# Expert blocks: tokens and hidden rows transposed on VectorE, two gather buffers, and weight reloads without a wait for earlier loads

## The chip, the cores and the metric

The kernel runs on one core of one Trainium2 chip. The metric is the device time of one execution in microseconds, lower is better.

## The reference

One transformer block on 1024 tokens of width 1024, all in float32: a modulated layer norm, a mixer (a gated linear recurrence of 4 heads beside a windowed attention of 8 heads), a residual and norm, and then a mixture of experts with a last residual and norm. The change lies in the mixture. Each token chooses 2 of 32 experts within one of 4 groups; for a block of tokens `x` of expert `e` the reference computes

```python
def expert_block(args):
    xblk, e = args
    hid = jax.nn.silu(xblk @ w1[e]) * (xblk @ w3[e])
    return hid @ w2[e]
```

with `w1`, `w3` of 1024 x 512 and `w2` of 512 x 1024 for each expert, 2 MB each. The two rows of a token are weighted and summed.

## The kernel before

Everything is written out by engine, with semaphores by hand. The mixer comes first, then the router, which fills tables: the experts' order, the number of blocks of each (`nblki`), the running end (`bendi`) and the tokens of each slot (`slot_tok`). A block is 32 slots (`BLK`) of one expert. The 2048 token rows make 78 blocks over 32 experts, an even number by padding. The order of the experts is set by their sizes and the list `AHEAD`, made by hand; only the first three are fixed.

**Weights.** There are three sets of buffers (`SETS`), each with `W1`, `W3` and `W2` of 16 KB in each of the 128 partitions. SyncE (SP) loads them. The first three experts' nine loads are issued before the loop. After them `load_expert` (L375) reads the expert of place `p` and the last block of the expert that held the set, waits for the gate and up load ahead to land (L378), waits until PE is done with gate and up of that last block (L379), issues `W1` and `W3` (`load_gate_up`, L348), waits for its own `W1` (L381) and for the down product (L382), and issues `W2` (`load_down`, L353). Each partition takes four pieces of 4 KB from memory, for `W1` and `W3` two neighbouring rows of the matrix four times, for `W2` one row four times.

**Tokens.** GpSimd (POOL) copies the 128 row numbers of a block (32 tokens, each as four quarters of 1 KB) into `pick` and issues an indirect DMA into the single buffer `xg` (L431 to L449): partition `q*32+r` then holds quarter `q` of token `r`. It waits for PE's transpose of the buffer before the next one.

**PE** (L1550) takes the blocks of an expert in a hardware loop. Gate and up come in two halves of the hidden width, each half 64 logical products (8 slices of the contraction, four column groups of the array, which hold gate and up of two slices of 128), each group giving 32 rows in one quarter of a bank of PSUM. A float32 product is two instructions, so a block has 128 of 128 columns here. Between them PE transposes the first hidden half (`transpose_hidden`, L1544) with the identity. Then 32 instructions of 256 columns make the down product; ahead of the last sixteen PE transposes the second hidden half and, once the gather has landed, the next block's tokens (`transpose_tokens`, L1534).

**ACT** applies Silu to each half (L691), copies the transposed tokens to `xT` (`evac_block`, L674), waits for the scaled rows and issues the store of 128 KB to `y_d` (L694), whose pieces are 1 KB (a quarter of a row). **DVE** multiplies Silu and up (L1164), copies the transposed hidden half (L1166), waits for the down product and for the store of two blocks ago, which read the same one of the two buffers `yo` (L1168), and scales the rows (L1169). PE waits for the previous block's scaling (`y_scaled`, L1572) before it writes the bank of the down product.

After the loop each token's two rows are gathered from `y_d`, combined, normed and stored.

## Time and profile before

| | us |
|---|---|
| Median of 3 runs | 1463.39 (1462.26 to 1466.12) |
| The profiled execution | 1468.26 |
| Its span, first to last instruction | 1466.4 |
| Mean granted clock of TensorE, share of full | 0.928 |
| Busy: PE | 1256.2 (86%) |
| Busy: PE weight loads | 810.1 (55%) |
| Busy: DVE | 626.6 (43%) |
| Busy: ACT | 285.0 (19%) |
| Busy: POOL | 133.7 (9%) |
| DMA, mean | 205 GB/s |

All further numbers are of the profiled execution, in us from the start of its span. Engines are PE (TensorE's products), PEld (its weight loads, which overlap PE), DVE, ACT, POOL and SP; a letter q behind an engine is its own sequencer, which issues DMAs. L1567 is line 1567 of the kernel. In DMA rows q1 is the queue that SP fills, q10 ACT's and q0 POOL's; a share is of all 16 DMA engines, so one engine that is busy throughout is 6.25%. An arrow `<-` names what a wait ended with, or the input of an operation. "area" and "ring" are the two large buffers in SBUF from which all tiles here are cut.

### The profile page before, as it was taken

To read this page: it belongs to the slowest core of one execution; us is meant where nothing else is said; L and a number is where in the kernel's file an instruction comes from. 1 tells how busy PE (TensorE), PEld (TensorE's weight loads), DVE (VectorE), ACT (ScalarE), POOL (GpSimd) and SP (SyncE) were. 2 spreads that over 40 slices of the span, in tenths; PEclk is the share of its full clock that TensorE was granted. 3 is DMA by queue.
4 is the path that set the end of the run, shared out by engine and by line. 5 is a ranking of instruction groups with operands and counts; after the bars stand their busy time and mean duration, and the time that the engine had idled before them with its cause. 6 is when DMAs were issued, how large, how long until landed. Compare 5 with 4: busy or idle time off the path is not lost.

```text
span 1466.4 us, 36613 instructions
## 1 busy us (share of the span) xinstructions
PE 1256.2 (86%) x15588; PEld 810.1 (55%) x15589; DVE 626.6 (43%) x1476; ACT 285.0 (19%) x624; POOL 133.7 (9%) x206
## 2 busy tenths in 40 slices
PE   5899999989999997899938889888786888888763
PEld 3445455535555555455526667666565666666531
DVE  4565576606666666278871111111111111121137
ACT  1200122224444442012111111111010111111112
POOL 0000100000000000000001111111110111111144
PEclk9998999989999996799959999999997998999977
DMA  9955600020000022321294686899999999969963
GB/s 322 335 173 203 230 0 0 16 100 1 1 1 0 1 58 115 105 77 67 94 385 177 240 337 253 325 362 366 361 350 341 371 348 366 364 238 361 361 238 137
DMA packets 98969, 299.96 MB, mean 205 GB/s; under 512 B 8762, under 2 KB 20186, under 8 KB 98796
## 3 DMA queue, kind: packets, MB, share of 16 engines
q1 hardware_dynamic: 72784, 250.62, 45.7%
q10 hardware_dynamic: 18428, 23.69, 4.7%
q0 software_dynamic: 7712, 25.05, 4.6%
q8 instruction: 29, 0.48, 0.1%
q14 instruction: 16, 0.13, 0.0%
HBM read 275.20 MB, written 24.13 MB: 204 GB/s over the span
## 4 chain that ended last, share of the span: by engine, by line
PE 49%; DMA 35%; DVE 9%; issue 3%; ACT 2%; SPq 1%; ACTq 1%; POOL 0%; POOLq 0%; DVEq 0%
DMA ring<-in_w 19%; PE ps L1294 13%; PE ps L1501 8%; DMA area<-in_w 8%; DMA area<-n_d,pick 6%; PE ps L1567 4%; PE ps L1426 4%; PE ps L1370 3%; PE ps L1582 2%; PE ps L1321 2%; PE ps L1260 1%; PE ps L1347 1%; PE ps L1537 1%; PE ps L1429 1%; PE ps L1404 1%
## 5 line engine op out<-in xcount | busy, mean ns | idle before, releaser
L1294 PE MATMUL ps<-hx,ring 128*128 128x512 f32 x544 | 260.5, 618 | 5.0 <-DVE hx L829 4.2
L1567 PE MATMUL ps<-ring,area 128*32 128x128 f32 x6400 | 211.5, 288 | 31.9 <-DMA ring<-in_w 24.2
L1567 PEld LDWEIGHTS ps<-ring,area 128*32 128x32 f32 x6400 | 188.7, 116 | 49.9 <-issue 41.7
L1164 DVE TENSOR_TENSOR area<-area,ps 64x128 f32<-64x128 f32 x156 | 45.5, 292 | 279.2 <-ACT area L691 279.2
L1294 PEld LDWEIGHTS ps<-hx,ring 128*128 128x128 f32 x544 | 100.6, 197 | 107.9 <-issue 107.0
L1567 PE MATMUL ps<-area 128*32 128x128 f32 x3584 | 115.2, 283 | 6.5 <-issue 3.9
L691 ACT ACTIVATE area<-ps 64x128 f32<-64x128 f32 x156 | 42.0, 269 | 396.9 <-PE ps L1567 396.9
L1501 PE MATMUL ps<-ring 128*128 128x512 f32 x256 | 115.3, 606 | 2.9 <-DVE ring L942 2.9
L1567 PEld LDWEIGHTS ps<-area 128*32 128x32 f32 x3584 | 102.3, 114 | 16.7 <-issue 11.9
L1582 PE MATMUL ps<-ring,area 128*32 128x256 f32 x1600 | 106.5, 384 | 1.7 <-DMA ring<-in_w 1.6
L1169 DVE TENSOR_TENSOR area<-ps,area 128x256 f32<-128x256 f32 x78 | 33.1, 425 | 163.1 <-PE ps L1582 163.1
L1537 PE MATMUL ps<-cf,area 128*128 128x128 f32 x158 | 39.0, 329 | 64.1 <-DMA area<-n_d,pick 64.1
L1370 PEld LDWEIGHTS ps<-area 128*128 128x128 f32 x448 | 62.5, 208 | 44.8 <-DVE area L897 24.7
L1501 PEld LDWEIGHTS ps<-ring 128*128 128x128 f32 x256 | 48.7, 194 | 61.2 <-issue 56.7
L432 POOL DMA_INDIRECT area<-n_d,pick x79 | 76.5, 969 | 60.3 <-POOL pick L446 60.0
L1370 PE MATMUL ps<-area 128*128 128x64 f32 (+1 forms) x448 | 64.5, 292 | 14.1 <-DVE area L897 10.9
L1166 DVE COPY area<-ps 128x64 f32<-128x64 f32 x156 | 35.0, 224 | 79.9 <-PE ps L1547 79.9
L677 ACT ACTIVATE area<-ps 128x256 f32<-128x256 f32 x79 | 30.3, 383 | 179.7 <-PE ps L1537 179.7
L1537 PEld LDWEIGHTS ps<-cf,area 128*128 128x128 f32 x158 | 25.0, 207 | 71.9 <-issue 70.2
L1582 PE MATMUL ps<-area 128*32 128x256 f32 x896 | 61.3, 391 | 2.5 <-DMA area<-in_w 2.5
L1426 PE MATMUL ps<-ring,hx 128*128 128x512 f32 x128 | 61.8, 627 | 0.0
L1582 PEld LDWEIGHTS ps<-ring,area 128*32 128x32 f32 x1600 | 45.6, 109 | 26.0 <-DMA ring<-in_w 2.7
(265 smaller groups left out, 1392.6 us busy)
## 6 DMA issues: line engine op xcount, KB each, us to landing
ring<-in_w SPq DMA_DIRECT2D x66, 2048.0 KB, 14.6
area<-in_w SPq DMA_DIRECT2D x30, 2048.0 KB, 13.3
ring<-in_ada_w SPq DMA_DIRECT2D x12, 2048.0 KB, 10.1
ring<-in_w_in SPq DMA_DIRECT2D x5, 2048.0 KB, 10.3
y_d<-area ACTq DMA_DIRECT2D x78, 128.0 KB
y_d<-area POOLq DMA_DIRECT2D x8, 512.0 KB, 12.9
area<-in_x ACTq DMA_DIRECT2D x8, 512.0 KB, 4.1
n_d<-area ACTq DMA_DIRECT2D x8, 512.0 KB, 2.9
```

The source lines that it names most:

```text
L432: nc.gpsimd.indirect_dma_start(out=xg, out_offset=None, in_=n2_d, in_offset=bass.IndirectOffsetOnAxis(ap=pick[:, 0:1], axis=0)).then_inc(x ...
L691: nc.scalar.activation(sl[2 * BLK:P, half * P:(half + 1) * P], bank(2 + half)[0:2 * BLK, 0:P], ACT.Silu).then_inc(silu_out, 1)
L1164: V.tensor_tensor(hid[2 * BLK:P, f], sl[2 * BLK:P, f], bank(2 + half)[2 * BLK:P, 0:P], ALU.mult).then_inc(hid_ready[half], 1)
L1166: V.tensor_copy(hidT[:, half * 2 * BLK:(half + 1) * 2 * BLK], bank(4 + half)[:, 0:2 * BLK]).then_inc(ht_evac[half], 1)
L1169: V.tensor_tensor(yo[s], bank(6)[:, 0:QW], gt2, ALU.mult).then_inc(y_scaled, 1)
L1294: last = M(bank(z % 2), lhsT=stationary[:, k], rhs=hT[:, k, half * HALF:(half + 1) * HALF], start=(k == 0), stop=(k == KD - 1))
L1370: last = M(bank(4 + s % 2)[:, i * n:(i + 1) * n], lhsT=a[:, i * P:(i + 1) * P], rhs=rhs, start=True, stop=True)
L1426: M(bank(i % 2), lhsT=hT[:, k, i * P:(i + 1) * P], rhs=view("hi")[:, k, :], start=(k == 0), stop=(k == KD - 1))
L1501: last = M(bank(2 * (t % 2) + half), lhsT=mixT[:, m, t * P:(t + 1) * P], rhs=wo[m // 4][:, m % 4, half * HALF:(half + 1) * HALF], start=(m ...
L1537: last = nc.tensor.transpose(bank(0)[:, c * P:(c + 1) * P], v[:, c, :], ident)
L1567: last = M(bank(2 + half)[g * BLK:(g + 1) * BLK, 0:P], lhsT=x_k, rhs=(w1v, w3v)[g // 2][:, k, f], start=(k == 0), stop=(k == KD - 1))
L1582: last = M(bank(6)[q * BLK:(q + 1) * BLK, 0:QW], lhsT=hidT[:, k * BLK:(k + 1) * BLK], rhs=w2v[:, k, q * QW:(q + 1) * QW], start=(k == 0), ...
```

## The change

Tokens and hidden rows are transposed by DVE in blocks of 32 x 32, which is enough because a block has 32 tokens; the contraction of a slice then runs over 32 columns in each of four groups of rows, and the host lays `w1`, `w3` and `w2` out to match, so that each partition's 16 KB lie in one piece. DVE's order in a block is: product and transpose of the first half, the same of the second, the transpose of the next block's tokens, the scaling. PE makes gate in full, then up in full, then down, and transposes nothing. ACT makes one Silu of 128 partitions by 128 columns and no copy. Tokens are gathered into two buffers: the gather for the block after next is issued once the tokens of a buffer are transposed. SP issues `W1` and `W3` when gate and up of the set's last block are done, and `W2` when its down product is, without the waits of L378 and L381. The nine first loads have the new layout too. The semaphores are renamed to match.

```diff
@@ -152,9 +152,8 @@
         cut[0] = tables0
-        xg, xT, sl, hid = (part(QW) for _ in range(4))
-        yo = [part(QW) for _ in range(2)]
-        hidT = part(4 * BLK)
+        xT, sl, hid, hidT = part(QW), part(P), part(P), part(P)
+        xg, yo = [part(QW) for _ in range(2)], [part(QW) for _ in range(2)]
         g2, b2 = part(D), part(D)
@@ -211,7 +210,7 @@
         slot_tok = sb("slot_tok", [P, MAX_BLOCKS + 2], i32)
-        pick = sb("pick", [P, 1], i32)
+        pick = sb("pick", [P, 2], i32)
...
@@ -347,12 +345,10 @@
                 for W, src, arrived_in in ((W1[b], w1, w1_in[b]), (W3[b], w3, w3_in[b])):
-                    sp.dma_start(W.rearrange("p (q r) -> p q r", q=Q4),
-                                 src[0][e].rearrange("o (q p c) f -> (o p) q (c f)", q=Q4, p=P)).then_inc(arrived_in, 16)
+                    sp.dma_start(W, src[e].rearrange("o p w -> (o p) w")).then_inc(arrived_in, 16)
             def load_down(b, e):
-                sp.dma_start(W2[b].rearrange("p (k f) -> p k f", k=4),
-                             w2[0][e].rearrange("o (k p) f -> (o p) k f", p=P)).then_inc(w2_in[b], 16)
+                sp.dma_start(W2[b], w2[e].rearrange("o p w -> (o p) w")).then_inc(w2_in[b], 16)
@@ -365,28 +361,25 @@
                     sp.wait_ge(signal, value)
-                sp.dma_start(dst.rearrange("p (q r) -> p q r", q=Q4),
-                             src[0][2:3].rearrange("o (q p c) f -> (o p) q (c f)", q=Q4, p=P)).then_inc(arrived_in, 16)
+                sp.dma_start(dst, src[2]).then_inc(arrived_in, 16)
             sp.wait_ge(rt_done, NT)
             load_down(2, slice(2, 3))
             sp.wait_ge(plan_ready, 1)
             sp.wait_ge(order_ready, 1)
-            def load_expert(b, p, turn):
+            def load_expert(b, p):
                 e = sp.value_load(orderi[0:1, bass.ds(p, 1)], min_val=0, max_val=NE - 1)
                 last = sp.value_load(bendi[0:1, bass.ds(p - SETS, 1)], min_val=1, max_val=MAX_BLOCKS)
-                sp.wait_ge(w3_in[b - 1], turn * 16 + (16 if b else 0))
-                sp.wait_ge(gu_done[1], last)
+                sp.wait_ge(up_done, last)
                 load_gate_up(b, bass.ds(e, 1))
-                sp.wait_ge(w1_in[b], turn * 16 + 16)
                 sp.wait_ge(y_done, last)
                 load_down(b, bass.ds(e, 1))
             with sp.Fori(1, NE // SETS) as i:
                 for b in range(SETS):
-                    load_expert(b, i * SETS + b, i)
+                    load_expert(b, i * SETS + b)
             for p in range(NE // SETS * SETS, NE):
-                load_expert(p % SETS, p, p // SETS)
+                load_expert(p % SETS, p)
@@ -428,25 +421,27 @@
-            def gather():
+            def gather(s):
                 nc.gpsimd.indirect_dma_start(
-                    out=xg, out_offset=None, in_=n2_d,
-                    in_offset=bass.IndirectOffsetOnAxis(ap=pick[:, 0:1], axis=0)).then_inc(xg_in, 16)
+                    out=xg[s], out_offset=None, in_=n2_d,
+                    in_offset=bass.IndirectOffsetOnAxis(ap=pick[:, s:s + 1], axis=0)).then_inc(xg_in[s], 16)
             pool.wait_ge(plan_ready, 1)
-            total = pool.value_load(bendi[0:1, NE - 1:NE], min_val=1, max_val=MAX_BLOCKS)
+            pairs = pool.value_load(paired[0:1, 3:4], min_val=1, max_val=MAX_BLOCKS // 2)
             picks = pool.alloc_register("picks")
             pool.reg_mov(picks, 2)
             pool.wait_ge(table_ready, 1)
-            nc.gpsimd.tensor_copy(pick[:], slot_tok[:, 0:1]).then_inc(pick_ready, 1)
+            nc.gpsimd.tensor_copy(pick[:], slot_tok[:, 0:2]).then_inc(pick_ready, 1)
             pool.wait_ge(pick_ready, 1)
-            gather()
-            with pool.Fori(0, total) as j:
-                pool.wait_ge(xg_t, j + 1)
-                nc.gpsimd.tensor_copy(pick[:], slot_tok[:, bass.ds(j + 1, 1)]).then_inc(pick_ready, 1)
-                pool.wait_ge(pick_ready, picks)
-                pool.reg_add(picks, picks, 1)
-                gather()
+            for s in range(2):
+                gather(s)
+            with pool.Fori(0, pairs) as j:
+                for s in range(2):
+                    pool.wait_ge(xT_ready, j * 2 + s + 1)
+                    nc.gpsimd.tensor_copy(pick[:, s:s + 1], slot_tok[:, bass.ds(j * 2 + s + 2, 1)]).then_inc(pick_ready, 1)
+                    pool.wait_ge(pick_ready, picks)
+                    pool.reg_add(picks, picks, 1)
+                    gather(s)
@@ -671,25 +666,17 @@
-            def evac_block(count):
-                act.wait_ge(xg_t, count)
-                nc.scalar.activation(xT, bank(0)[:, 0:QW], ACT.Copy).then_inc(xT_evac, 1)
             nc.scalar.preload_act_table(ACT.Silu)
             act.wait_ge(table_ready, 1)
             act.wait_ge(order_ready, 1)
             for dst, src in ((g2, ln2_g), (b2, ln2_b)):
                 act.dma_start(dst, src.broadcast_to([P, D])).then_inc(tail_rows, 16)
-            evac_block(1)
             act.wait_ge(plan_ready, 1)
             pairs = act.value_load(paired[0:1, 3:4], min_val=1, max_val=MAX_BLOCKS // 2)
             with act.Fori(0, pairs) as j:
                 for s in range(2):
-                    for half in range(2):
-                        act.wait_ge(gu_done[half], j * 2 + s + 1)
-                        nc.scalar.activation(sl[2 * BLK:P, half * P:(half + 1) * P], bank(2 + half)[0:2 * BLK, 0:P], ACT.Silu).then_inc(silu_out, 1)
-                    evac_block(j * 2 + s + 2)
+                    act.wait_ge(gate_done, j * 2 + s + 1)
+                    nc.scalar.activation(sl, bank(2)[:, 0:P], ACT.Silu).then_inc(silu_out, 1)
                     act.wait_ge(y_scaled, j * 2 + s + 2)
@@ -1156,14 +1143,19 @@
                 dve.sem_inc(y_out[s], 16)
+            dve.wait_ge(xg_in[0], 16)
+            V.transpose(xT, xg[0]).then_inc(xT_ready, 1)
             with dve.Fori(0, pairs) as j:
                 for s in range(2):
+                    dve.wait_ge(silu_out, j * 2 + s + 1)
+                    dve.wait_ge(up_done, j * 2 + s + 1)
                     for half in range(2):
-                        f = slice(half * P, (half + 1) * P)
-                        dve.wait_ge(silu_out, j * 4 + 2 * s + half + 1)
-                        V.tensor_tensor(hid[2 * BLK:P, f], sl[2 * BLK:P, f], bank(2 + half)[2 * BLK:P, 0:P], ALU.mult).then_inc(hid_ready[half], 1)
-                        dve.wait_ge(ht_done, j * 4 + 2 * s + half + 1)
-                        V.tensor_copy(hidT[:, half * 2 * BLK:(half + 1) * 2 * BLK], bank(4 + half)[:, 0:2 * BLK]).then_inc(ht_evac[half], 1)
+                        f = slice(half * 2 * BLK, (half + 1) * 2 * BLK)
+                        V.tensor_tensor(hid[:, f], sl[:, f], bank(3)[:, f], ALU.mult).then_inc(hid_ready, 1)
+                        dve.wait_ge(hid_ready, j * 4 + s * 2 + half + 1)
+                        V.transpose(hidT[:, f], hid[:, f]).then_inc(hidT_ready, 1)
+                    dve.wait_ge(xg_in[1 - s], j * 16 + 16 + 16 * s)
+                    V.transpose(xT, xg[1 - s]).then_inc(xT_ready, 1)
                     dve.wait_ge(y_done, j * 2 + s + 1)
...
@@ -1525,59 +1517,30 @@
             blocks = pe.alloc_register("blocks")
-            arrivals = pe.alloc_register("arrivals")
-            gated = [pe.alloc_register(f"gated{half}") for half in range(2)]
-            for counter in (blocks, *gated):
-                pe.reg_mov(counter, 1)
-            pe.reg_mov(arrivals, 32)
-            def transpose_tokens():
-                v = xg.rearrange("p (m c) -> p c m", c=2)
-                for c in range(2):
-                    last = nc.tensor.transpose(bank(0)[:, c * P:(c + 1) * P], v[:, c, :], ident)
-                last.then_inc(xg_t, 1)
-            pe.wait_ge(table_ready, 1)
-            pe.wait_ge(xg_in, 16)
-            transpose_tokens()
-            def transpose_hidden(half):
-                pe.wait_ge(hid_ready[half], gated[half])
-                pe.reg_add(gated[half], gated[half], 1)
-                nc.tensor.transpose(bank(4 + half)[:, 0:2 * BLK], hid[2 * BLK:P, half * P:(half + 1) * P],
-                                    ident[2 * BLK:P, 2 * BLK:P]).then_inc(ht_done, 1)
+            halves_done = pe.alloc_register("halves_done")
+            pe.reg_mov(blocks, 1)
+            pe.reg_mov(halves_done, 1)
             def expert(i, b):
                 w1v, w3v = (s[b].rearrange("p (k f) -> p k f", k=KD) for s in (W1, W3))
                 w2v = W2[b].rearrange("p (k f) -> p k f", k=4)
                 own = pe.value_load(nblki[0:1, bass.ds(i * SETS + b, 1)], min_val=1, max_val=MAX_EXPERT)
                 with pe.Fori(0, own):
-                    pe.wait_ge(w1_in[b], i * 16 + 16)
-                    pe.wait_ge(w3_in[b], i * 16 + 16)
-                    pe.wait_ge(xT_evac, blocks)
-                    for half in range(2):
+                    pe.wait_ge(xT_ready, blocks)
+                    for W, arrived_in, o, done in ((w1v, w1_in, bank(2), gate_done), (w3v, w3_in, bank(3), up_done)):
+                        pe.wait_ge(arrived_in[b], i * 16 + 16)
                         for k in range(KD):
-                            if half and k == KD // 2:
-                                transpose_hidden(0)
-                            q, c = k // 2, k % 2
-                            x_k = xT[:, c * P + q * BLK:c * P + (q + 1) * BLK]
                             for g in range(4):
-                                f = slice((2 * half + g % 2) * P, (2 * half + g % 2 + 1) * P)
-                                last = M(bank(2 + half)[g * BLK:(g + 1) * BLK, 0:P], lhsT=x_k, rhs=(w1v, w3v)[g // 2][:, k, f],
-                                         start=(k == 0), stop=(k == KD - 1))
-                        last.then_inc(gu_done[half], 1)
+                                last = M(o[g * BLK:(g + 1) * BLK, 0:P], lhsT=xT[:, k * BLK:(k + 1) * BLK],
+                                         rhs=W[:, k, g * P:(g + 1) * P], start=(k == 0), stop=(k == KD - 1))
+                        last.then_inc(done, 1)
                     pe.wait_ge(w2_in[b], i * 16 + 16)
                     pe.wait_ge(y_scaled, blocks)
                     for k in range(4):
-                        if k == 2:
-                            transpose_hidden(1)
-                            pe.wait_ge(xg_in, arrivals)
-                            pe.reg_add(arrivals, arrivals, 16)
-                            transpose_tokens()
                         if k % 2 == 0:
-                            pe.wait_ge(ht_evac[k // 2], blocks)
+                            pe.wait_ge(hidT_ready, halves_done)
+                            pe.reg_add(halves_done, halves_done, 1)
                         for q in range(Q4):
@@ -1648,8 +1611,11 @@
     for k in ("hg_norm", "attn_sinks", "rel_bias", "ada_w", "ada_b", "ln1_g", "ln1_b", "ln2_g", "ln2_b", "w_group",
-              "b_group", "w_sub", "b_sub", "w1", "w3", "w2"):
+              "b_group", "w_sub", "b_sub"):
         given[k] = np.ascontiguousarray(inputs[k])
+    for k, groups, cols in (("w1", Q4, DE), ("w3", Q4, DE), ("w2", DE // P, D)):
+        w = np.asarray(inputs[k])[0].reshape(NE, groups, -1, BLK, cols)
+        given[k] = np.ascontiguousarray(w.transpose(0, 1, 3, 2, 4).reshape(NE, P, -1))
     given["c_f32"], given["c_masks"], given["c_onehot"] = constants()
```

## Rows read from the trace of the kernel before

**Rows 1.** Timeline of the start of the expert stage: start us, us, what.

```profile
771.12 0.32 PEld L1537 LDWEIGHTS ps<-cf,area 128*128 128x128 f32 x2 [5.96 <-issue]
...
772.60 4.92 PEld L1567 LDWEIGHTS ps<-ring,area 128*32 128x32 f32 x96 [1.16 <-issue]
...
792.11 0.95 SPq L350 DMA_DIRECT2D ring<-in_w  x2
```

**Rows 2.** Lines of DVE: duration ns least/median/most, first and last start us.

```profile
L1092 DVE STREAM_TRANSPOSE area<-area x1: 211/211/211, 753.4 to 753.4; 128x32 f32<-128x32 f32 x1
...
L1166 DVE COPY area<-ps x156: 223/224/226, 778.0 to 1401.4; 128x64 f32<-128x64 f32 x156
...
L1169 DVE TENSOR_TENSOR area<-ps,area x78: 423/425/426, 781.7 to 1402.8; 128x256 f32<-128x256 f32 x78
```

**Rows 3.** Expert stage: us; busy PE, PEld, DVE, ACT, POOL; clock, DMA share, GB/s.

```profile
792.00:1400.00 608.00, 507.87 (x12300) 389.69 (x12289) 109.24 (x375) 68.98 (x225) 86.29 (x150) 0.95 0.88 333
```

**Rows 4.** Waits of SP, 790 to 1400 us: total, times, longest, in us.

```profile
SPq L354 <- DMA ring<-in_w: 205.3, 20, 12.1
SPq L379 <- PE ps L1567: 123.2, 10, 25.6
SPq L354 <- DMA area<-in_w: 91.2, 9, 12.0
SPq L350 <- DMA ring<-in_w: 66.3, 15, 5.1
```

**Rows 5.** Waits of all engines, 790 to 1400 us, same columns.

```profile
DVE area L1169 <- PE ps L1582: 159.2, 75, 3.8
...
PE ps L1537 <- DMA area<-n_d,pick: 58.3, 54, 2.3
...
PE ps L1567 <- DMA ring<-in_w: 24.2, 4, 10.2
```

**Rows 6.** Timeline of one undisturbed block.

```profile
905.22 2.75 PEld L1567 LDWEIGHTS ps<-area 128*32 128x32 f32 x96
...
909.15 0.67 PEld L1582 LDWEIGHTS ps<-area 128*32 128x32 f32 x16
909.26 1.05 PE L1582 MATMUL ps<-area 128*32 128x256 f32 x16
909.51 0.27 ACT L691 ACTIVATE area<-ps 64x128 f32<-64x128 f32 x1 [1.82 <-PE ps L1567]
...
911.55 2.75 PEld L1567 LDWEIGHTS ps<-area 128*32 128x32 f32 x96
```

**Rows 7.** DMA issues of the whole run: KB each, median us to landing.

```profile
ring<-in_w SPq DMA_DIRECT2D x66, 2048.0 KB, 14.6
area<-in_w SPq DMA_DIRECT2D x30, 2048.0 KB, 13.3
...
y_d<-area ACTq DMA_DIRECT2D x78, 128.0 KB
...
area<-n_d,pick POOLq DMA_INDIRECT x79, 5.8
```

**Rows 8.** DMA queues, 1099 to 1100 us: packets, MB, share of 16 engines.

```profile
q1 hardware_dynamic: 96, 0.39, 95.4%
q10 hardware_dynamic: 20, 0.02, 5.8%
```

**Rows 9.** DMA queues, 914.5 to 915.5 us, same columns.

```profile
q10 hardware_dynamic: 88, 0.09, 25.3%
```

**Rows 10.** DMA queues, 67 to 69 us, same columns.

```profile
q0 software_dynamic: 72, 0.74, 86.6%
q1 hardware_dynamic: 68, 0.13, 17.1%
```

**Rows 11.** Timeline of the last row store: issue, and the line that waited.

```profile
1403.42 0.56 ACTq L694 DMA_DIRECT2D y_d<-area  x1
1406.91 0.06 DVE L1175 MEMSET small<- 128x1 f32 x1 [3.66 <-DMA y_d<-area]
```

More of the change, by code:

```diff
@@ L259, in block_kernel @@
         pick_ready = sem("pick_ready")
-        xg_in, xg_t, xT_evac = sem("xg_in"), sem("xg_t"), sem("xT_evac")
-        gu_done = [sem("gu_done0"), sem("gu_done1")]
-        hid_ready, ht_evac = [sem("hid_ready0"), sem("hid_ready1")], [sem("ht_evac0"), sem("ht_evac1")]
-        silu_out, ht_done, y_done, y_scaled = (sem(n) for n in ("silu_out", "ht_done", "y_done", "y_scaled"))
+        xg_in, xT_ready = [sem("xg_in0"), sem("xg_in1")], sem("xT_ready")
+        gate_done, up_done, silu_out, hid_ready, hidT_ready, y_done, y_scaled = (sem(n) for n in (
+            "gate_done", "up_done", "silu_out", "hid_ready", "hidT_ready", "y_done", "y_scaled"))
         y_out = [sem("y_out0"), sem("y_out1")]
@@ L1173, in _ @@
                 dve.wait_ge(y_out[s], pairs * 16 + 16)
-            dve.wait_ge(xg_in, pairs * 32 + 16)
+                dve.wait_ge(xg_in[s], pairs * 16 + 16)
             V.memset(stats[:, 0, 0:1], 0.0).then_inc(blocks_out, 1)
```

## The prediction

> **What bounds the kernel now.** I read the stages first. The expert stage, from the first reload of a weight set at 792.1 us to the last block's scaling at 1402.8 us [rows 1, 2], is 611 us of the span of 1466.4, and nothing outside it changes but its start. In it PE is busy 508 us of 608 and the DMA engines 0.88 of the time [rows 3]: neither is alone the bound. Then SP's waits: 363 us (205.3 + 91.2 + 66.3) and more for earlier loads to land, and only ten waits, 123.2 us, for PE to give a set back [rows 4]. So ten times the weight queue ran dry because PE held all three sets; between these the loads are back to back. Then the waits of the engines: PE waits 58.3 us for the gather of the next tokens, in 54 blocks, and 24.2 us for weights; DVE's scaling of a block's rows (L1169) waits for PE alone, never for the store of two blocks ago [rows 5].
>
> **The change part by part.** The sum is made against the profiled execution, 1468.3 us, of which 1466.4 are its span; that is 4.9 us above the median of 1463.4.
>
> *A block without DMA beside it* takes 911.55 - 905.22 = 6.33 us now: 3.93 to the first down product, of which about 0.2 is a transpose of the hidden half, then 2.4 [rows 6]. Afterwards PE has 3.7 for gate and up; from the last one to the start of the reader 0.36, as ACT starts now; a product of 64 columns, 0.22 by the copy of 64 columns; a block transpose of 64 columns, which I put at 0.24 (32 columns take 0.211) [rows 2]; two hand-overs, 0.2; then 32 down products, 0.67 + 0.9 = 1.6 by what sixteen take. That is 6.3, no change. If the transpose moved a column in twice the time of the copy, each would cost 0.07 more, 5 us over 78 blocks; if it overlapped better, 0.1 less a block: -8 to +5, taken as 0. The second half and the token transpose (0.22 + 0.24 + 0.44) lie under the down products; without that cover they would cost 0.9 a block. Merging ACT's two Silu into one of 128 columns lies under the up products, and dropping ACT's copy of the tokens frees it.
>
> *The start*: tokens transposed at 771.12, first weights in PE at 772.60 [rows 1]. DVE's transpose (0.44) replaces both steps: -0.9.
>
> *The second gather buffer* removes up to 58.3 us. A gather lands 5.8 us after issue [rows 7], and it now has nearly two blocks, 12.6 us, for it. POOL's queue is no longer waited for. What is late next is weights or row stores.
>
> *The SP waits removed* are worth 0. Where they stood, one load was always still in flight, and only the order of work on a full queue changes. If that cover were gone (a queue that drains before the next issue) they would be worth 1.5 us a time, 29 times. What is queued behind them comes earlier, and this makes the backlog ahead of row stores no shorter; POOL's and ACT's queues are not reordered.
>
> *The layout of the weights* is the step that decides. Each partition's row becomes 16 KB in one piece, for all three matrices, where now it is four pieces of 4 KB. There are 66 + 30 loads of 2 MB, 87 of them in the stage, and 78 row stores of 128 KB [rows 7]. In 1 us of a full queue, 96 pieces of 4 KB take 95.4% of 16 engines, 159 ns each; beside them go 20 pieces of the row store, 1 KB and 46 ns each. Alone, that store moves 88 pieces in 1 us at 25.3%, four engines' worth [rows 8, 9]. So the store lives on four engines, and there every 1 KB piece is followed by one weight piece: 4 x 1 us / 20 = 0.2 us = 46 + 159 ns. The early part of the kernel shows that the turn goes by pieces, not by bytes: 72 pieces of 10 KB (385 ns each) and 68 pieces, nearly all of 2 KB, pass in the same 2 us [rows 10]. By the prices of 1, 4 and 10 KB (37.7 ns a KB), 16 KB takes 0.61 us. A row store has 32 pieces on each of its engines. Beside weights it takes 32 x 0.2 = 6.6 us now, and 32 x (0.61 + 0.046) = **21 us** afterwards; plus about 2 us to land (1403.42 to 1406.91 is 3.5 for 1.5 of pieces [rows 11]).
>
> The Trainium skill, "DMA: Bandwidth & Descriptors", section "Queues, rings and completion order", says that an engine goes round its queues a packet at a time, and this trace agrees for the case of one piece a turn.
>
> DVE holds two row buffers and waits for the store of two blocks ago ahead of L1169. Behind that wait stand the next block's product and transposes; ACT's next Silu stands behind it too, and PE's down products wait for y_scaled. So beside weights, after two blocks PE advances by one block in 21 us, not 8.1 (608/75). The engines' work does not grow; what is lost is overlap.
>
> The sum: loads of one set are 24 pieces an engine, 24 x 0.655 = 15.7 us. Sets come back in stretches that end where PE falls behind, ten now, so 87/9.7 = 9 loads a stretch: 47.2 us each, 456 us in all. In a stretch PE does 2 blocks into free buffers and 47.2/21 = 2.25 more, 41 in all. 75 blocks stand in the stage, so 34 are left to run with idle weight queues: 34 x 6.3 = 214. Each stretch ends with 2.0 us of landing and a first block at half clock (96 weight loads take 4.92 us instead of 2.75 after a long idle, +2.2 [rows 1, 6]): 9.7 x 4.2 = 41. Together 711 against 611: **+100**, less 0.9. The bounds: if the stretches fell apart into single sets (2.75 blocks each, 80 in 29), all blocks would hide and the stage would be the four engines' own work, 87 x 8 x 0.61 + 75 x (32 x 0.046 + 2 x 0.17) = 560, with 29 starts of 1.5 us 604: -7. If no free buffer were ever found, 456 + 53 x 6.3 = 790: +179. I take +99, as the ten waits of now are the nearest row for how the stretches fall, and the range 37 to 157 above today for this case. Gathers, 2 pieces an engine, land up to 7 us later in a stretch and can only show where PE is held anyway.
>
> **The rivals.** (1) *The rows do not go out as 16 KB pieces, or large pieces are interleaved*: the largest piece on a hardware queue so far is 4 KB, and the 10 KB ones went by the software queue, which speaks for it; nothing else does. Then the store keeps its 6.6 us, the gather waits go, and the stage is left to the DMA engines: the idle of the weight queue (123.2 us, less the one load, 32 x 0.2 = 6.4 us, that was still under way at each of the ten waits, leaves 59) is what a faster PE can shorten. I take a third to a half of it, -20 to -30, as 4 engines are full for the rest. Time 1440. This ends faster, and it decides from a store under 12.6 us, two blocks. Chance 0.14.
>
> The Trainium skill, "Perfetto Trace Analysis", section "Optimizing DMA Performance", says that large descriptors are what matters where engines are the bound; by it the change is a gain. From rows: 4 x 159 = 636 ns against 611, 8 pieces, 87 loads, 17 us, which is inside this rival.
>
> (2) *Several 1 KB pieces pass in one turn*, up to 4 KB: a store then has 8 turns, 8 x (0.61 + 4 x 0.046) = 6.4 us, and never holds a block; time 1435. The 20 beside 96 speak against it. Chance 0.03.
>
> The Trainium skill has 4096 B as the preferred packet and boundary of a turn ("DMA: Bandwidth & Descriptors", section "SWDGE vs HWDGE vs iDMA"); that is this rival.
>
> (3) *The long store is hidden after all*, stretches falling apart into single sets: 604 to 630 us for the stage, time 1455 to 1482, middle 1470. For it: 78 blocks over 32 experts (96 loads, three each) are 2.4 apiece, under the 2.75 that fit. Against: a one-block expert needs 6.3 us and its loads 15.7, so stretches join. Chance 0.11.
>
> **How the numbers follow.** The likeliest case, chance 0.72: 1463.4 + 99 = 1562, own range 1500 to 1620. The range 1466 to 1622 adds rival 3. A measurement of this kernel tells 0.3%, 4.4 us, from no change. Faster: rivals 1 and 2, 0.17. Same: where rival 3 lies near 1463, 0.04. Slower: 0.79.
>
> **What would show it.** Right: the packets of SP's queue fall by some 37,000 (96 loads, 512 to 128 each); DVE waits for y_d 130 us or more in all, single waits up to 20 us; no PE wait for the gather outside stretches; PE periods near 6.3 us where the weight queue is idle and some 21 where it is full; DMA share of the stage down to 0.7. The block step is wrong if undisturbed periods differ from 6.3 by over 0.1. The whole is wrong if weight packets stay at 4 KB, or if 1 KB pieces come closer than 0.6 us apart on their engines beside 16 KB ones.

## The result and the profile after

The changed kernel takes 1550.95 us (median of 4 runs, 1549.31 to 1555.24), where the kernel before took 1464.76 (4 runs, 1462.26 to 1467.13): a ratio of 1.059, 95% interval 1.056 to 1.062, 86 us slower. The profiled execution took 1555.24 us, with a granted TensorE clock of 0.885 in the mean (0.928 before). Runs that are over 1.5% above the fastest of the same kernel are left out of comparisons.

The page of the kernel after. First the span, the busy time by engine, SP's queue (packets, MB, share of 16 engines) and the last chain by line:

```profile
span 1553.3 us, 35714 instructions
...
PE 1192.2 (77%) x15274; PEld 789.9 (51%) x15275; DVE 635.9 (41%) x1555; ACT 234.4 (15%) x467; POOL 134.7 (9%) x207
...
q1 hardware_dynamic: 35920, 250.62, 40.4%
...
DMA y_d<-area 24%; PE ps L1286 12%; PE ps L1534 10%; PE ps L1545 8%; PE ps L1493 7%; PE ps L1418 4%; PE ps L1362 3%; PE ps L1313 2%; PE ps L1252 1%; PE ps L1339 1%; PE ps L1421 1%; PE ps L1396 1%; DVE area L1156 1%; DVE area L1154 1%; DVE area L1161 1%
```

SP's queue moves the same bytes in 35920 packets instead of 72784, and a quarter of the chain that ended last (24%) now runs through row stores: DVE waits to overwrite a row buffer that a store still reads. Before, DVE's scaling waited for PE alone [rows 5].

The stage by windows (columns as in [rows 3]), whole and for one stretch of back-to-back weight loads:

```profile
792.00:1489.00 697.00, 449.03 (x12075) 372.10 (x12068) 118.74 (x455) 20.80 (x75) 86.27 (x150) 0.85 0.72 290
1114.00:1162.00 48.00, 23.45 (x636) 19.13 (x628) 5.35 (x21) 1.11 (x4) 4.60 (x8) 0.81 0.97 405
```

The DMA share falls from 0.88 to 0.72 although the bytes are the same: the engines are less loaded and the stage is longer. In the second row, 48 us of full queues, PE is busy 23.5 us. There the clock is 0.81, by what the rows further down show: PE has stood for 11.65 us, and its next 32 down products take 3.64 us, where they take 1.93 in an undisturbed block: the lower of the clock's two levels (granted clock 0.50 in these 3.64 us, 1.00 in the undisturbed block), and it costs 1.7 us each time here.

The waits of the stage (us in total, times, longest):

```profile
DVE area L1161 <- DMA y_d<-area: 280.5, 24, 17.2
PE ps L1545 <- DVE area L1156: 246.7, 76, 13.2
...
ACT area L679 <- DVE area L1161: 174.7, 11, 19.9
ACT area L679 <- issue: 166.8, 10, 20.0
```

These are one wait, passed on. DVE stands 280.5 us, in 24 pieces of up to 17.2, for the store of two blocks ago. PE's down products then wait for the hidden transpose that stands behind it on DVE (246.7, of which some 55 are there without the store too: with 4 KB pieces the same wait comes to 55.0), and ACT's next Silu and store stand behind the scaling too (174.7, and the "issue" row 166.8, where ACT's sequencer waited with nothing else to show for it). PE's waits for the gather and for weights [rows 5] are gone altogether. SP waits for PE alone:

```profile
SPq L348 <- PE ps L1534: 464.2, 29, 60.6
SPq L351 <- PE ps L1545: 127.9, 29, 15.8
```

A block without DMA beside it, in the timeline (answers to [rows 6]):

```profile
906.50 3.65 PEld L1534 LDWEIGHTS ps<-area 128*32 128x32 f32 x128
...
910.80 0.24 DVE L1156 STREAM_TRANSPOSE area<-area 128x64 f32<-128x64 f32 x1
...
911.26 1.48 PEld L1545 LDWEIGHTS ps<-area 128*32 128x32 f32 x32 [1.11 <-issue]
911.29 1.93 PE L1545 MATMUL ps<-area 128*32 128x256 f32 x32 [0.87 <-DVE area L1156]
911.36 0.40 DVE L1158 STREAM_TRANSPOSE area<-area 128x256 f32<-128x256 f32 x1
...
912.80 3.65 PEld L1534 LDWEIGHTS ps<-area 128*32 128x32 f32 x128
```

The 128 weight loads of gate and up are 64 products of two instructions each. From one start of gate and up to the next, 912.80 - 906.50 = 6.30 us (6.33 before).

A stretch of nine loads, the same view at another place: row stores (L681), scaling (L1161) and what stands behind them:

```profile
1116.16 0.56 ACTq L681 DMA_DIRECT2D y_d<-area  x1
...
1122.46 0.56 ACTq L681 DMA_DIRECT2D y_d<-area  x1
...
1140.97 0.42 DVE L1161 TENSOR_TENSOR area<-ps,area 128x256 f32<-128x256 f32 x1 [14.05 <-DMA y_d<-area]
1141.56 0.56 ACTq L681 DMA_DIRECT2D y_d<-area  x1
1142.48 0.28 ACT L679 ACTIVATE area<-ps 128x128 f32<-128x128 f32 x1 [18.31 <-issue]
...
1143.54 3.64 PE L1545 MATMUL ps<-ring,area 128*32 128x256 f32 x32 [11.65 <-DVE area L1156]
...
1160.91 0.55 ACTq L681 DMA_DIRECT2D y_d<-area  x1
```

The scaling at 1140.97 had been held 14.05 us. The store that it waited for had been issued at 1116.16, 24.8 us earlier. Silu follows after it, then the down products. Stores leave at 1122.46, 1141.56 and 1160.91: 19.1 and 19.4 us apart. The queues in 10 us of this stretch (packets, MB, share):

```profile
q1 hardware_dynamic: 285, 4.15, 97.3%
q10 hardware_dynamic: 67, 0.06, 1.8%
```

4.15 MB are 253 pieces of 16 KB (the other packets of the row are small ones), and they share 97.3% of 16 engines for 10 us: 160 x 0.973 / 253 = 0.615 us a piece. In the same time 67 packets of the store went through its four engines, one per 10 x 4 / 67 = 0.60 us and engine. The weight queue's 285 packets on 16 engines are 71 on four, so it is **about one store packet for each weight packet**, no more.

The start, and the last scaling of the stage (answers to [rows 1, 2]):

```profile
768.25 0.32 DVE L1125 TENSOR_SCALAR slot_tok<-ps,cf 128x96 int32<-128x96 f32 x1 [2.98 <-PE ps L1513]
...
774.43 0.45 DVE L1147 STREAM_TRANSPOSE area<-area 128x256 f32<-128x256 f32 x1 [4.16 <-DMA area<-n_d,pick]
775.00 5.31 PEld L1534 LDWEIGHTS ps<-ring,area 128*32 128x32 f32 x128 [7.17 <-issue]
...
793.42 0.83 SPq L348 DMA_DIRECT2D ring<-in_w  x2
```

```profile
L1161 DVE TENSOR_TENSOR area<-ps,area x78: 424/424/426, 783.5 to 1489.5; 128x256 f32<-128x256 f32 x78
```

From the first reload to the last scaling, 1489.5 - 793.4 = 696.1 us, where it was 1402.8 - 792.1 = 610.7: +85.4, which is nearly all of the 86.9 us by which the span grew.

### The profile page after: what moved, and what is told of

It reads as the page before. It is cut to its first block, busy times and chain, and to the rows that moved or that the text cites. A ratio compares the mean times of both kernels' runs of the same rounds, so it can differ in the third digit from the quotient of the medians.

```text
span 1553.3 us, 35714 instructions
## 1 busy us (share of the span) xinstructions
PE 1192.2 (77%) x15274; PEld 789.9 (51%) x15275; DVE 635.9 (41%) x1555; ACT 234.4 (15%) x467; POOL 134.7 (9%) x207
## 3 DMA queue, kind: packets, MB, share of 16 engines
q1 hardware_dynamic: 35920, 250.62, 40.4%
q10 hardware_dynamic: 18428, 23.69, 4.6%
## 4 chain that ended last, share of the span: by engine, by line
PE 56%; DMA 26%; DVE 10%; issue 3%; ACT 2%; ACTq 1%; DVEq 0%; POOL 0%; POOLq 0%
DMA y_d<-area 24%; PE ps L1286 12%; PE ps L1534 10%; PE ps L1545 8%; PE ps L1493 7%; PE ps L1418 4%; PE ps L1362 3%; PE ps L1313 2%; PE ps L1252 1%; PE ps L1339 1%; PE ps L1421 1%; PE ps L1396 1%; DVE area L1156 1%; DVE area L1154 1%; DVE area L1161 1%
## 5 line engine op out<-in xcount | busy, mean ns | idle before, releaser
L1545 PE MATMUL ps<-ring,area 128*32 128x256 f32 x1600 | 112.5, 428 | 145.8 <-DVE area L1156 145.8
L1534 PE MATMUL ps<-ring,area 128*32 128x128 f32 x6400 | 190.0, 277 | 7.6 <-DVE area L1147 6.8
L1534 PEld LDWEIGHTS ps<-ring,area 128*32 128x32 f32 x6400 | 182.1, 112 | 19.3 <-issue 15.9
L1161 DVE TENSOR_TENSOR area<-ps,area 128x256 f32<-128x256 f32 x78 | 33.1, 424 | 372.7 <-DMA y_d<-area 280.5
L1545 PEld LDWEIGHTS ps<-ring,area 128*32 128x32 f32 x1600 | 60.5, 120 | 183.3 <-issue 168.6
L1545 PE MATMUL ps<-area 128*32 128x256 f32 x896 | 66.3, 442 | 103.3 <-DVE area L1156 102.7
L679 ACT ACTIVATE area<-ps 128x128 f32<-128x128 f32 x78 | 21.6, 277 | 708.7 <-PE ps L1534 367.2
L1154 DVE TENSOR_TENSOR area<-area,ps 128x64 f32<-128x64 f32 x156 | 31.4, 202 | 214.6 <-PE ps L1534 191.4
L1534 PEld LDWEIGHTS ps<-area 128*32 128x32 f32 x3584 | 108.4, 116 | 6.7 <-issue 5.3
L1534 PE MATMUL ps<-area 128*32 128x128 f32 x3584 | 111.2, 284 | 0.0
L1545 PEld LDWEIGHTS ps<-area 128*32 128x32 f32 x896 | 34.8, 124 | 126.2 <-issue 118.8
L441 POOL COPY pick<-slot_tok 128x1 int32 x78 | 14.2, 182 | 562.7 <-DVE area L1158 559.1
L1252 PE MATMUL ps<-ring,area 128*128 128x512 f32 x64 | 32.1, 659 | 16.0 <-DMA ring<-in_ada_w 16.0
```

The source lines that it names most:

```text
L679: nc.scalar.activation(sl, bank(2)[:, 0:P], ACT.Silu).then_inc(silu_out, 1)
L1154: V.tensor_tensor(hid[:, f], sl[:, f], bank(3)[:, f], ALU.mult).then_inc(hid_ready, 1)
L1161: V.tensor_tensor(yo[s], bank(6)[:, 0:QW], gt2, ALU.mult).then_inc(y_scaled, 1)
L1252: last = M(bank(2 + n % 2), lhsT=cond_wide[:, k, :], rhs=view(f"ada{n}")[:, k, :], start=(k == 0), stop=(k == KD - 1))
L1534: last = M(o[g * BLK:(g + 1) * BLK, 0:P], lhsT=xT[:, k * BLK:(k + 1) * BLK], rhs=W[:, k, g * P:(g + 1) * P], start=(k == 0), stop=(k == KD ...
L1545: last = M(bank(6)[q * BLK:(q + 1) * BLK, 0:QW], lhsT=hidT[:, k * BLK:(k + 1) * BLK], rhs=w2v[:, k, q * QW:(q + 1) * QW], start=(k == 0), ...
```

## The experiments

The first theory is the prediction's: long weight pieces slow the row stores on their four engines until DVE has no free row buffer. Its rivals are that the loss lies in the rest of the change (DVE's longer queue, PE's order), or in the loads that SP issues earlier.

### The change with weights in four pieces of 4 KB (k4), and in two of 8 KB (k8)

Only the layout and the load differ from the kernel after; the figure of `q` is 4 or 2:

```diff
-sp.dma_start(W, src[e].rearrange("o p w -> (o p) w"))
+sp.dma_start(W.rearrange("p (q r) -> p q r", q=4), src[e].rearrange("o q p r -> (o p) q r"))
-given[k] = ...reshape(NE, P, -1)
+given[k] = ...reshape(NE, P, 4, -1).transpose(0, 2, 1, 3)
```

> The changed kernel with one thing altered: the weights are laid out in memory so that each partition's 16 KB are four pieces of 4 KB again. Theory M (a store's 1 KB pieces pass one for each weight piece, so long weight pieces hold the store, and the store holds DVE and PE): the store falls back to about 6.6 us of pieces beside weights, DVE's wait for y_d in L1161-equivalent falls from 280 us to under 10, and the time to 1430 to 1450, below the kernel before, because the second gather buffer then pays. Theory O (the new order of the block on DVE and PE, or the longer weight queue, is what costs): the time stays within 1 per cent of 1551 and the wait for y_d stays.

> The changed kernel with two pieces of 8 KB. Theory M: a store takes 32 x (0.31 + 0.046) = 11.4 us of pieces beside weights, 14 with its landing, against 12.6 for two blocks: it still holds PE, but PE advances by a block in 11.4 us rather than 21. Time between the two, 1500 to 1530. Theory B (it is not the turn but bytes or bandwidth): the same as with 16 KB or the same as with 4 KB, within 0.5 per cent.

With 4 KB: 1444.94 us, ratio 0.986 (0.9845 to 0.9878). With 8 KB: 1511.26, 1.031 (1.030 to 1.033). So the rest of the change is worth 1466.1 - 1444.9 = 21 us, as the first rival of the prediction had it, and the long pieces cost 106 more. How the 21 us divide among the second gather buffer, the transposes on DVE and SP's waits is not shown. The 8 KB kernel lies between, and its waits are shorter but more frequent than with 16 KB:

```profile
DVE area L1161 <- DMA y_d<-area: 300.5, 41, 8.8
```

The time of the 4 KB kernel came out as expected, but not its waits:

```profile
DVE area L1161 <- DMA y_d<-area: 42.2, 17, 3.9
...
PE ps L1545 <- DMA ring<-in_w: 29.9, 9, 4.8
...
PE ps L1534 <- DMA ring<-in_w: 26.1, 9, 4.7
...
PE ps L1545 <- DMA area<-in_w: 18.9, 5, 4.8
...
PE ps L1534 <- DMA area<-in_w: 7.3, 3, 3.4
```

42.2 us for the stores are left where under 10 were expected. The store at 1125.46 held the scaling up to 1137.88, 12.4 us, where the prediction had 6.6 + 2 = 8.6:

```profile
1125.46 0.56 ACTq L681 DMA_DIRECT2D y_d<-area  x1
...
1137.88 0.42 DVE L1161 TENSOR_TENSOR area<-ps,area 128x256 f32<-128x256 f32 x1 [1.93 <-DMA y_d<-area]
```

Stores beside weights begin late. In the packets of this trace, each of the 14 stores that was issued beside weights with nothing left of the store before has its first piece 3.8 to 4.4 us after the issue; beside an idle weight queue it is 1.2 to 1.4. The pieces then take 6.2 to 7.1 us, mostly more than a block's 6.3, and in a long stretch each waits for the one before: from 925.5 to 958.8 six are issued 6.6 to 6.7 us apart, begin 5.3 us after their issue, just as the one before ends, and end after 12.0. The store at 1125.46 began after 4.7, when the one before ended, and its last piece moved after 11.7. So even with 4 KB pieces the pace of long stretches is that of the stores. The kernel after has the same delay: 3.8 to 4.4 us in 12 such stores. Its queues from the issue of the store at 1116.16 to 1120, beside weights, then from 1120 to 1124 (packets, MB, share):

```profile
q1 hardware_dynamic: 102, 1.51, 93.0%
```

```profile
q1 hardware_dynamic: 107, 1.65, 96.5%
...
q10 hardware_dynamic: 23, 0.02, 1.7%
```

ACT's queue (q10) has no row in the first: for 3.8 us not one of its pieces moved. What PE gained by the gather waits that are gone (58.3 us), it gave back in part in waits for weights: 82.2 us by the four rows above, against 30.9 in the kernel before.

### The kernel before with the new weight pieces alone (b16)

The kernel before, each partition's 16 KB laid out by the host and loaded in one piece; everything else stays, SP's waits too.

```diff
-sp.dma_start(W.rearrange("p (q r) -> p q r", q=Q4), src[0][e].rearrange("o (q p c) f -> (o p) q (c f)", ...))
+sp.dma_start(W, src[e].rearrange("o p w -> (o p) w"))
...
+w = np.asarray(inputs[k])[0].reshape(NE, Q4, P, -1)
+given[k] = np.ascontiguousarray(w.transpose(0, 2, 1, 3).reshape(NE, P, -1))
```

> The kernel before with one thing altered: the weights are laid out so that each partition's 16 KB are one piece, in the old order of rows; all engines and waits as before. Theory M: this alone brings the whole loss, DVE waits for y_d over 150 us, and with the single gather buffer, whose pieces have to wait for their turn as well, the time is 1545 to 1600. Theory O (the new order of the block, or the waits taken from SP, is what costs): 1455 to 1475.

Its four runs scatter: 1547.20, 1556.56, 1571.78 and 1573.86 us. The first two, 1551.9 in the mean, lie 86 us above the kernel before (1466.1); two are too few for an interval. The wait that this kernel never had is there:

```profile
DVE area L1166 <- DMA y_d<-area: 150.1, 17, 15.9
```

The layout alone brings a loss of the size of the whole change's, with PE's transposes, a single gather buffer and SP's waits in place.

### The row store spread over all 16 DMA engines (y16_16k, y16_4k, k8_y16, before_y16)

The store's outermost dimension is four quarters, and it ran on four engines [rows 9]. Here it is four DMAs of 32 partitions each, and the semaphore counts 64 instead of 16 (`rows` stands for the block's 32 rows; DVE's waits for the store count in 64s too):

```diff
-act.dma_start(y_d[rows, :].rearrange("r (q c) -> q r c", q=Q4), yo[s]).then_inc(y_out[s], 16)
+for q in range(Q4):
+    act.dma_start(y_d[rows, q * QW:(q + 1) * QW], yo[s][q * BLK:(q + 1) * BLK, :]).then_inc(y_out[s], 16)
```

It was put into the kernel after as it is, with 4 KB and with 8 KB weight pieces, and into the kernel before.

> The changed kernel, weights in 16 KB pieces, with the store of a block's rows issued as four DMAs of 32 partitions each, so that it is spread over 16 engines (8 pieces on each) and not over four (32 on each). Theory M: a store takes 8 x 0.655 = 5.2 us of pieces beside weights, under two blocks, so DVE's wait for y_d goes and the time falls to 1400 to 1430; the four engines lose their extra work too, so all engines finish a load together. Theory B (long pieces slow things by themselves, not through the store's turns): stays above 1500.

> The changed kernel with both: weights in 4 KB pieces and the store spread over 16 engines. Theory M: a store takes 8 x 0.2 = 1.6 us of pieces, so no wait for y_d is left, which in the run with 16 KB pieces and 16 engines still came to 136 us in 47 waits. Against that each load takes 4 per cent longer by the piece prices (4 x 159 against 611 ns). 1365 to 1385, at or below the 1384 of that run. If the price of short pieces counts for more than the waits: 1385 to 1400.

> The kernel before with the store alone changed, to four DMAs of 32 partitions over 16 engines. Theory M: the four engines that each carried a whole store's 32 pieces were what set the pace of the weights (6.4 us a load against 5.4 on the others), so loads land sooner although nothing waited for a store: 1425 to 1445; what is left above the y16_4k run is the single gather buffer. If the store only matters through the wait for y_d, of which the kernel before has none: 1460 to 1470.

> The changed kernel with weights in 8 KB pieces and the store spread over 16 engines. Theory M: the store's pieces take 8 x (0.31 + 0.046) = 2.8 us, against 5.2 with 16 KB and 1.6 with 4 KB, so most of the 136 us of waits for y_d of the 16 KB run go, while the piece price stays near the best (2 x 0.31 us for 16 KB's 0.61 and 4 KB's 0.636): 1370 to 1384, a ratio to the kernel before of 0.935 to 0.945. If the three are bound by the same thing (the DMA engines at their full rate), it lies between 1384 and 1392.

| kernel | median us | ratio to before (95%) |
|---|---|---|
| after, 16 KB pieces | 1383.73 | 0.945 (0.943 to 0.947) |
| after, 8 KB pieces | 1384.45 | 0.945 (0.943 to 0.947) |
| after, 4 KB pieces | 1391.87 | 0.949 (0.944 to 0.953) |
| before | 1442.27 | 0.984 (0.980 to 0.987) |

The first takes 167 us off the kernel after: with the same 16 KB pieces, the loss is more than undone. It came out below its expected range, and one of its expectations failed: waits of DVE for the store are left.

```profile
DVE area L1162 <- DMA y_d<-area: 135.6, 47, 4.1
```

They are many and short (4.1 us at most, not 17.2), and the kernel is no slower than the 8 KB one, 1383.7 against 1384.5. There DVE waits for stores nowhere in the stage, and neither does it in the 4 KB one, whose wait for PE alone is

```profile
DVE area L1162 <- PE ps L1546: 147.7, 75, 6.0
```

The 4 KB one came out 7 us above its expected 1365 to 1385, in the range of its rival, the price of short pieces; the intervals of 4 KB and 16 KB overlap, so the rival isn't shown either. The 8 KB one came out half a microsecond above its expected 1370 to 1384, at the edge of its rival's 1384 to 1392, which has all three bound by the DMA engines: the 136 us of waits for stores went, and the time did not follow. The kernel with 16 KB pieces, in a window (columns as in [rows 3]), runs its DMA engines full while PE stays at work:

```profile
1150.00:1200.00 50.00, 39.42 (x1112) 33.70 (x1107) 10.78 (x42) 1.94 (x7) 8.05 (x14) 0.97 1.01 425
```

Its queues in the same 50 us (packets, MB, share):

```profile
q1 hardware_dynamic: 1330, 19.43, 91.1%
q10 hardware_dynamic: 1331, 0.91, 5.6%
```

1330 packets of weights and 1331 of stores: the queues take turns packet by packet, and the small packets count. 19.43 MB are 1186 pieces of 16 KB; the other 144 have 4 bytes each, one per load and engine. A store over 16 engines is four DMAs and ends each of them with one such packet on each engine, 64 in all, where a store over four engines has 4: ACT's queue has 23108 packets in this run and 18428 in the kernel after, 60 more for each of 78 stores. So an engine has 8 + 4 = 12 store packets, and at 50 x 16 / 1331 = 0.60 us each they take 7.2 us, not the 5.2 expected. That is more than a block's 6.3, and it is the pace of this window: twelve stores in a row, from 1114.57 on, are issued 7.2 us apart in the mean, each begins about when the one before ends, and DVE waits a little for most.

The kernel before gains 1.6% by the spread store alone, although its DVE never waited for a store. Its waits, and 200 us of its window, beside the same window and the long stretch of the kernel before:

```profile
DVE area L1170 <- PE ps L1583: 136.8, 77, 3.5
...
PE ps L1538 <- DMA area<-n_d,pick: 33.6, 55, 1.7
```

```profile
1000.00:1200.00 200.00, 168.54 (x4255) 127.53 (x4248) 37.45 (x129) 23.99 (x78) 29.01 (x52) 1.00 1.01 401
```

```profile
923.40:1288.00 364.60, 300.49 (x7216) 230.50 (x7215) 63.90 (x220) 40.52 (x132) 50.63 (x88) 0.93 0.96 359
1000.00:1200.00 200.00, 159.46 (x3807) 121.66 (x3807) 33.93 (x117) 21.56 (x70) 26.65 (x47) 0.92 0.96 360
```

Over the same 200 us the DMA engines move 401 GB/s instead of 360, and the median load into `ring` lands 10.8 us after its issue, not 14.6 [rows 7]. By the prices of the pieces, a weight load beside a store takes 32 x (159 + 46) ns = 6.6 us on the four engines that carry both, and 32 x 159 ns = 5.1 us on the other twelve, which then run ahead and idle in part (0.96 of the window busy, and 1.01 afterwards). That reading of the gain is worked out; what the runs show is the gain and the fuller engines. PE's granted clock in the window is 1.00 too, where it was 0.92: whether that is part of the cause or follows from PE waiting less is not shown.

The Trainium skill, "DMA: Bandwidth & Descriptors", section "Why a DMA increments its semaphore by 16 and not by 1", has the number of engines of a DMA as the largest number up to 16 that divides the outermost dimension of both sides. By it four quarters give 4 engines and 32 partitions give 16, and the runs agree.

### SP's two waits put back (after_spwait), and taken from the kernel before (before_nowait)

```diff
+sp.wait_ge(w3_in[b - 1], turn * 16 + (16 if b else 0))
 sp.wait_ge(up_done, last)
 load_gate_up(b, bass.ds(e, 1))
+sp.wait_ge(w1_in[b], turn * 16 + 16)
 sp.wait_ge(y_done, last)
```

The second kernel has the same two lines taken out of `load_expert` of the kernel before.

> The changed kernel with SP's two waits put back (for the gate and up load ahead before W1 and W3, for its own W1 before W2), weights in 16 KB pieces. Theory M as predicted: the turn is by pieces, not by how many loads are queued, so 1540 to 1560. Rival Q (the deeper queue is part of the loss, as it keeps weights in the turn for longer): 1515 to 1535.

> The kernel before with SP's two waits taken away and nothing else. As predicted, one load was always in flight where they stood, so they cost nothing: 1460 to 1472. If they held loads back: below 1455. If they shielded the store or the gather: above 1475.

1554.39 us, 1.060 (1.055 to 1.064), against 1.059 (1.056 to 1.062) without the waits; and 1462.44, 0.997 (0.995 to 0.999). In the first SP waits for loads again, and DVE's wait stays as it was (281.7 against 280.5 us):

```profile
SPq L351 <- DMA ring<-in_w: 150.3, 20, 10.1
SPq L351 <- DMA area<-in_w: 57.7, 9, 10.1
```

```profile
DVE area L1163 <- DMA y_d<-area: 281.7, 24, 17.2
```

So issuing the loads earlier costs nothing, and in the kernel before it gains 4.3 us, 0.3% (0.1 to 0.5). The rival of the loads is out.

## Why the prediction was right or wrong

The sign, the place and the mechanism were right: +99 was predicted and +86 measured, by the DVE wait for `y_d` that the section on what would show it had named. Of its signs, SP's packets fell by 36864, the wait for stores came to 280.5 us with single ones of 17.2, the gather waits went, the free period was 6.30 us, the DMA share 0.72. One step of the sum missed, and the total came near by luck in part. Step by step:

- **An undisturbed block**: 6.30 us against 6.3. A transpose of 64 columns takes 0.245 us against 0.24, the token transpose 0.40 against 0.44.
- **The start**: -0.9 was predicted. From the table of slots to PE's first weights it was 772.60 - 765.45 = 7.15 us, and is 775.00 - 768.25 = 6.75: -0.4. It starts 2.4 us later on the clock only because what lies ahead of it ended later.
- **SP's waits**: 0 was predicted. Put back, they change nothing that can be told (1.060 against 1.059); taken from the kernel before, they give 4.3 us.
- **The second gather buffer**: the 58.3 us of waits went in full, but the time gained is less: in the 4 KB kernel PE's waits for weights rise by 51.3 us. The prediction had put this kernel (its first rival) at 20 to 30 us less, and 21 were measured.
- **A store beside 16 KB pieces**: the piece is 0.61 us as predicted, and one store packet passes for each weight packet. Stores and the blocks behind them come 19.1 to 19.4 us apart, where 21 stood in the sum: this term was 9% too large. The small packets make up the difference: on an engine a load is 8 pieces and one packet of 4 bytes, and a store 32 pieces and one such packet, so a turn takes 8/9 x 0.611 + 0.046 = 0.589 us, and 33 of them 19.4. For a single store, issue to release was not the pieces plus 2 us: the first piece came 4 us after the issue.
- **The stretches: this step failed.** "So ten times the weight queue ran dry because PE held all three sets" took SP's ten waits for PE [rows 4] for ten empty queues. Taking the weight packets of that trace one after another, with a gap of over 1.2 us for an empty queue, there were four gaps within the stage, so five stretches: the longest ran from 923.4 to 1289, the DMA share in it 0.96 (the window row above). The other SP waits ended while a load was under way. The prediction said so itself where it priced the waits, and yet counted ten stretches. Nor did the number carry over: after the change, counted in the same way, there are 13, six of nine loads (49.1 us each, 47.2 predicted), four of six (33.3) and three of three (17.8), 482 us in all against 456. In them 47 blocks end, against 41, so that 28 are left to run alone, 28 x 6.3 = 176 us against 214; ends and restarts are the rest, 696 - 482 - 176 = 38 against 41. The sum predicted, 711, and the 696 measured agree as well as they do only because more stretches and more blocks hidden in them work against each other.

The rivals: the long pieces were real and not interleaved, which removes the first and second for this kernel, though the first one's number is the right one for 4 KB pieces. The third, that stretches fall apart into single sets, holds for three of 13 alone.

The Trainium skill, "Perfetto Trace Analysis", section "Optimizing DMA Performance", holds large descriptors to be what matters where the DMA engines are the bound. Here the weight queue was in fact active for less time, 482 us against 559 before (the stretches of that trace, 18.8, 19.0, 57.9, 365.6 and 97.9 us), and the kernel 6% slower. By the prices of the pieces, a load takes 8 x (611 + 46) ns = 5.3 us on an engine that it shares with a store, where it took 6.6, as fewer store pieces go out beside it: the rule holds for the transfer, and the measurement decides for the kernel. With the stores spread, pieces of 16 KB do no harm.

## What to carry to other kernels

Before you lengthen the pieces of a busy DMA queue, look for short transfers on other queues that something waits for, and price them as (their pieces on one engine) x (the long piece + the short one); compare that with the time the buffers allow, here two blocks. Look next at how many engines the short transfer uses: the same store beside 16 KB pieces took 19 us over four engines and 7 over 16. Count the small packet that ends each DMA on each engine as a turn of its own: it is why four DMAs over 16 engines did not bring the 5 us expected. A store that is hidden can still cost time; spreading it gained 1.6% in the kernel before. Don't count waits as empty queues; ask the queue's own view.

## What the runs showed of the hardware

- Two hardware queues on one engine take turns packet by packet, whatever the packets' length, 16 KB, 4 KB, 1 KB or 4 bytes: 1330 against 1331 packets in 50 us. Beside 16 KB pieces a store gets one packet in per 0.60 us, beside 4 KB ones one per 0.2 us [rows 8].
- Beside a full weight queue the first piece of a store moves 3.8 to 4.4 us after its issue, with 4 KB weight pieces and with 16 KB ones, if no earlier store is under way; beside an idle queue it is 1.2 to 1.4 us in the 4 KB kernel. As the length of the weight pieces doesn't alter it, it is no wait for a fixed number of them. What it is was not tried.
- The kernel before, whose stores load four of the 16 engines, moved 360 GB/s over 200 us, and 401 with the stores spread.
- With 16 KB pieces and spread stores, the DMA engines moved 425 GB/s over 50 us at a DMA share of 1.01 (1150 to 1200); with 4 KB pieces and spread stores the same window had 409.
